# Griffin-style decoder layer on 8 cores: a new order for the first value groups and the loads of x

**Profiler page.** The page is one execution under the profiler, slowest core; times in us unless marked ns, Lnnn a source line. Parts: engine busy times, 40 slices in busy tenths (PEclk is TensorE's granted clock), DMA queues, the critical chain, the costliest instruction groups (busy, mean ns, idle before and its releaser), DMA issues.

```text
span 1582.2 us, 30747 instructions; the slowest of 8 cores (1574.8 to 1582.2 us)
## 1 busy us (share of the span) xinstructions
PE 1522.8 (96%) x10948; PEld 896.7 (57%) x11012; DVE 598.3 (38%) x1060; ACT 560.4 (35%) x1164; POOL 204.5 (13%) x319
## 2 busy tenths in 40 slices
PE   3899999999999999999999999999999999999997
PEld 1455555556666567655555666666666666665443
DVE  2755443565452444354334422222222222222243
ACT  2655665675565355543233311111111111111222
POOL 0001000342441011111110000001001001011000
PEclk9999999999999999999999999999999999999999
DMA  8832631458777988989796263443434434547772
GB/s 208 256 118 37 111 68 28 121 131 171 169 176 150 197 139 143 155 158 182 131 154 108 45 129 61 75 66 63 79 61 71 71 60 71 90 68 140 157 256 87
DMA packets 69026, 188.27 MB, mean 119 GB/s; under 512 B 12144, under 2 KB 22640, under 8 KB 64112
## 3 DMA queue, kind: packets, MB, share of 16 engines
q0 software_dynamic: 39824, 118.51, 46.1%
q1 hardware_dynamic: 29056, 67.78, 13.3%
HBM read 278.86 MB, written 22.54 MB: 190 GB/s over the span
## 4 chain that ended last, share of the span: by engine, by line
PE 89%; DMA 4%; DVE 2%; ACT 2%; issue 2%; POOL 0%; DVEq 0%; ACTq 0%; SPq 0%; POOLq 0%
PE dps L669 83%; DMA xt<-x 2%; DMA wu<-wt 1%; PE dps L736 1%; DMA wu<-w_outt 1%; ACT xs L986 1%; PE pu L958 1%; PE asc L669 0%; PE aav L669 0%; PE sav L669 0%; PE ssc L842 0%; DVE xs L1278 0%; PE st L747 0%; PE st L748 0%; PE pos L953 0%
## 5 line engine op out<-in xcount | busy, mean ns | idle before, releaser
L669 PE MATMUL dps<-hT,wu 128*128 128x384 bf16 (+2 forms) x5369 | 922.7, 327 | 3.2 <-DVE qT L1335 0.9
L669 PEld LDWEIGHTS dps<-hT,wu 128*128 128x128 bf16 x5376 | 515.7, 98 | 349.0 <-issue 8.6
L1187 ACT ACTIVATE gt<-dps,cols 128x384 f32<-128x384 f32 x144 | 83.6, 580 | 464.3 <-PE dps L669 464.3
L1628 POOL DMA_DIRECT2D wu<-wt x136 | 73.9, 545 | 925.6 <-PE dps L669 849.8
L1540 DVE SCALAR_TENSOR_TENSOR tt<-gt,dps 128x384 f32<-128x384 f32 x96 | 53.4, 556 | 262.1 <-PE dps L669 262.1
L669 PE MATMUL dps<-wu,merged 128*128 128x512 bf16 x564 | 124.2, 379 | 3.7 <-DMA wu<-w_outt 2.1
L669 PEld LDWEIGHTS dps<-wu,merged 128*128 128x128 bf16 x576 | 56.2, 98 | 71.6 <-issue 4.7
L1538 DVE SCALAR_TENSOR_TENSOR acc<-gt,dps 128x384 f32<-128x384 f32 x48 | 26.7, 556 | 145.6 <-PE dps L669 145.6
L669 PE MATMUL dps<-wu,hT 128*128 128x512 bf16 x275 | 65.1, 388 | 6.1 <-DVE hT L1296 3.3
L669 PE MATMUL dps<-aconv,wu 128*128 128x384 bf16 x384 | 70.2, 326 | 0.0
L669 PE MATMUL dps<-ob,wu 128*128 128x384 bf16 x384 | 70.2, 326 | 0.0
(11 more groups left out here) (208 smaller groups left out, 1543.0 us busy)
## 6 DMA issues: line engine op xcount, KB each, us to landing
wu<-wt POOLq DMA_DIRECT2D x136, 512.0 KB, 6.9
wu<-w_proj POOLq DMA_DIRECT2D x48, 256.0 KB, 5.7
xt<-x SPq DMA_DIRECT2D x9, 1024.0 KB, 12.4
xr<-x SPq DMA_DIRECT2D x9, 1024.0 KB, 10.2
xt<-xprev SPq DMA_DIRECT2D x8, 1024.0 KB, 6.1
S0f<-shgrn SPq DMA_DIRECT2D x32, 256.0 KB, 4.2
hgrn_s<-S0f SPq DMA_DIRECT2D x32, 256.0 KB, 3.3
wu<-w_kv POOLq DMA_DIRECT2D x16, 512.0 KB, 10.9
```

What stands on the lines that cost most here:

```text
L669: ins = e.matmul(out=out, lhsT=l, rhs=r, start=(i == 0), stop=(i == n - 1))
L1187: e.activation(out=gt[n % 2], in_=dps[bank_of[d_no[s]]][:, 0:384], func=AF.Tanh, scale=0.5, bias=cols[:, C_BGATE + i * 16 + f:C_BGATE + i ...
L1628: e.dma_start(out=view, in_=src).then_inc(sem, 16)
```

**Old kernel.**

- median of 3 runs: 1721.12 us (1580.58, 1721.12, 1726.34)
- profiled execution, its own time: 1583.79 us
- its span (slowest core): 1582.2 us; the cores 1574.8 to 1582.2 us
- TensorE busy: 1522.8 us, 96%
- VectorE / ScalarE / GpSimd busy: 598.3 / 560.4 / 204.5 us
- DMA: 188.27 MB, mean 119 GB/s
- chain that ended last: PE 89%, DMA 4%, DVE 2%, ACT 2%, issue 2%

**Reference program.**

```python
h = rmsnorm(x, g_pre)                       # x: (tokens, 2048)
proj = h @ w_in                             # to 3 conv parts, hq, hf, hi, hog, aq, a_silu, gates
# A) u = c_val*sigmoid(c_glu) -> causal depthwise conv, width 31 -> LayerNorm -> silu, * silu(c_silu)
# B) f = lb+(1-lb)*sigmoid(hf); v = hi        hi: the "value" columns
#    S = diag(f) S + k v ; o = q S, chunkwise; rmsnorm(o)*silu(hog)
# C) softmax(aq mk^T) mv * silu(a_silu)
merged = gt0*(a@w_conv_out) + gt1*(b@w_hgrn_out) + gt2*(c@w_attn_out)
y = rmsnorm(x + merged @ w_out, g_final)
```

**Modification.** The steps ahead of the F groups get a new order. TensorE first runs small matmuls on constants into a bank that nobody reads ("warm"). The first three value groups are cut into quarters of four matmuls, one for each weight unit, and lie in three banks (the third is a bank that is otherwise used later), so that their quarters can be interleaved with the transposes of tiles 0 to 3. From the fourth value group on, the transposes of the next tile stand in the middle of a group instead of ahead of it. Transposes signal after each half, and VectorE multiplies each half of the first nine tiles by itself, with a semaphore for each. ScalarE's norm of tile j + 2 stands ahead of its copy of V(0, j), where it was tile j + 3. SyncE no longer waits for three weight units before it loads the third x tile.

```diff
-    put("NA", 0)
-    put("NA", 1)
-    put("NT", 0)
-    for j in range(9):
+    for j in range(3):
+        put("NA", j)
+        put("NT", j)
+    put("VS")
+    put("NA", 3)
+    put("V", 0, 0)
+    put("V", 0, 1)
+    put("NT", 3)
+    put("NA", 4)
+    put("V", 0, 2)
+    for j in range(3, 9):
+        put("NA", j + 2)
+        put("V", 0, j)
         put("NT", j + 1)
-        put("NA", 2 if j == 0 else j + 3)
-        put("V", 0, j)
-        if j == 0:
-            put("NA", 3)
-        if j == 8:
-            put("I")
+    put("I")
+    put("NA", 11)
...
+        def warm(n):
+            for _ in range(n):
+                e.matmul(out=idle[:, 0:P], lhsT=zero_bf, rhs=ones_bf, start=True, stop=True)
+
+        def turn(i):
+            e.wait_ge(nx_dve, i + 1)
+            if i >= 2:
+                e.wait_ge(ne_dve, i - 1)
+            for k in range(KC):
+                ins = e.transpose(out=tp[i % 2][:, k, :], in_=xn[i % 3][:, k * P:(k + 1) * P], identity=ident_bf)
+                if k % 8 == 7:
+                    ins.then_inc(nt_pe, 1)
+
+        def quarter(j, q):
+            key = uses[j][q]
+            w = await_w(e, f_loads[key])
+            w_done[f_loads[key]] = (d_pe, last_use[key] + 1)
+            e.wait_ge(*((nh_dve, j + 1) if q < 2 else (ne_dve, j + 1)))
+            for k in range(4 * q, 4 * q + 4):
+                ins = e.matmul(out=dps[bank_of[j]], lhsT=hT[:, k, TAIL + j * P:TAIL + (j + 1) * P], rhs=w[:, k % 4, :], start=(k == 0), stop=(k == KC - 1))
+            if q == 3:
+                ins.then_inc(d_pe, 1)
...
+            if kind == "VS":
+                warm(64)
+                e.wait_ge(i_dve, 6)
+                turn(0)
+                quarter(0, 0)
+                warm(16)
+                turn(1)
+                quarter(0, 1)
+                quarter(1, 0)
+                quarter(1, 1)
+                warm(8)
+                turn(2)
+                for j, q in ((2, 0), (2, 1), (0, 2), (1, 2), (2, 2), (0, 3), (1, 3)):
+                    quarter(j, q)
+                turn(3)
+                quarter(2, 3)
...
+                if j > 2:
+                    bank(s)
+                    quarter(j, 0)
+                    quarter(j, 1)
+                    turn(j + 1)
+                    quarter(j, 2)
+                    quarter(j, 3)
...
-        e.wait_ge(i_dve, 6)
+        e.wait_ge(i_dve, 5)
...
+                if i < 9:
+                    e.wait_ge(nt_pe, 2 * i + 1)
+                    e.tensor_tensor(out=dst[:, 0:8, :], in0=tp[i % 2][:, 0:8, :], in1=g16[:, 0:8, :].to_broadcast([P, 8, P]), op=ALU.mult).then_inc(nh_dve, 1)
+                    e.wait_ge(nt_pe, 2 * i + 2)
+                    e.tensor_tensor(out=dst[:, 8:KC, :], in0=tp[i % 2][:, 8:KC, :], in1=g16[:, 8:KC, :].to_broadcast([P, 8, P]), op=ALU.mult).then_inc(ne_dve, 1)
...
-            if i == 2:
-
-                for u in range(3):
-                    e.wait_ge(w_sem[u], 16)
```

More of the change, by code:

```diff
@@ L434, in build_program @@
             bank_of.append((i - (trio if i < duo else late)) % 3)
+        elif i == 2:
+            bank_of.append(3)
         else:
-            bank_of.append((i - (0 if i < trio else duo)) % 2)
+            bank_of.append((i - (0 if i < 2 else 1 if i < trio else duo)) % 2)
         bank_prev.append(had.get(bank_of[i]))
@@ L536, in build_program @@
         po = st.enter_context(nc.psum_tensor("po", [P, 4, P], F32))[:]
-        for i in range(3):
+        for i in range(2):
             st.enter_context(nc.psum_tensor("over%d" % i, [P, 512], F32))
+        idle = st.enter_context(nc.psum_tensor("idle", [P, 512], F32))[:]
         pss = st.enter_context(nc.psum_tensor("pss", [P, 512], F32))[:]
@@ L544, in build_program @@
         dps.append(st.enter_context(nc.psum_tensor("dps2", [P, 512], F32))[:])
+        dps.append(pss)
         for i in range(2):
@@ L562, in build_program @@
     n_act, nx_dve, ne_dve, nt_pe = S("n_act"), S("nx_dve"), S("ne_dve"), S("nt_pe")
+    nh_dve = S("nh_dve")
     d_pe, v_act, pv_act, f_act, q_dve, pf_act, g_act, g_dve, go_dve = S("d_pe"), S("v_act"), S("pv_act"), S("f_act"), S("q_dve"), S("pf_act"), S("g_act"), S("g_dve"), S("go_dve")
@@ L693, in front @@
         def front(s):
             kind = s[0]
[L695 to L702, removed]
+            if kind == "VS":
[14 more added lines that the diff above has]
+                quarter(2, 3)
+            elif kind == "NT":
+                if s[1] > 9:
+                    turn(s[1])
+            elif kind == "V" and s[1] == 0:
+                j = s[2]
+                if j > 2:
[5 more added lines that the diff above has]
+                    quarter(j, 3)
@@ L705, in front @@
                 out = bank(s)
-                if hb == 0:
-                    e.wait_ge(ne_dve, j + 1)
                 group(out, [(hT[:, k, TAIL + j * P:TAIL + (j + 1) * P], w_of(s, k // 4)[:, k % 4, :]) for k in range(KC)]).then_inc(d_pe, 1)
@@ L984, in front @@
                 if i >= 3:
-                    e.wait_ge(nt_pe, i - 2)
+                    e.wait_ge(nt_pe, 2 * i - 4)
                 e.activation(out=xn[i % 3], in_=xt[i % 3], func=AF.Square, accum_out=g3[:, 0:1]).then_inc(n_act, 1)
@@ L1292, in front @@
                 dst = hT[:, :, TAIL + i * P:TAIL + (i + 1) * P] if i < 9 else hTp[:, :, (i - 9) * P:(i - 8) * P]
-                e.wait_ge(nt_pe, i + 1)
                 if i == 0:
                     e.wait_ge(cols_in, 16)
-                e.tensor_tensor(out=dst, in0=tp[i % 2], in1=g16.to_broadcast([P, KC, P]), op=ALU.mult).then_inc(ne_dve, 1)
+                if i < 9:
[3 more added lines that the diff above has]
+                    e.tensor_tensor(out=dst[:, 8:KC, :], in0=tp[i % 2][:, 8:KC, :], in1=g16[:, 8:KC, :].to_broadcast([P, 8, P]), op=ALU.mult).then_inc(ne_dve, 1)
+                else:
+                    e.wait_ge(nt_pe, 2 * i + 2)
+                    e.tensor_tensor(out=dst, in0=tp[i % 2], in1=g16.to_broadcast([P, KC, P]), op=ALU.mult).then_inc(ne_dve, 1)
                 if i == 16:
```

**Forecast.** TensorE was taken to bound the kernel except before the first F group, where loads of x do; about 7 us of earlier transfers plus 1 us of short waits gave 8 us less, 1713 us from the median, range 1568 to 1723 us.

**Outcome.** Change in run time: +0.33%.

The changed kernel takes 1.0033 times the time of the kernel before (95% interval 1.0022 to 1.0044), that is about 5.2 us more; its median is 1588.4 us. Executions in which one die ran slower than the other at a lower clock (from 1607 us up) are left out of every ratio and mean here; that is why the median before, 1721.12 us, is no yardstick, and the other executions of that kernel, 1580.6 to 1587.1 us with a median near 1583 us, are. The profiled execution took 1588.36 us.

The account below looks back on a forecast made before the run.

Parts of the forecast that it names:

- 8 us less: Whole kernel: about 8 us gained ahead of the first F group should remain at the end; from the median, 1713 us.
- within 2%: Whole kernel: the case that the time changes by at most 2% either way; chance 0.84.
- TensorE is not the limit ahead of the first F group; the loads of x are.: Before the first F group at 77.87 us: TensorE waits 26.5 us for normalized tiles, behind which stand loads of x.
- The transfers up to the ninth tile end about 7 us earlier.: Loads ahead of the F groups: 4 us from 38 to 48 us and 2.7 us from 12 to 26 us.
- The hole from 38 to 48 us: DMA engines busy only 0.59 of this time, so it holds 0.4 x 10 = 4 us of transfer to gain.
- The other 2.7 us: Loads from 12 to 26 us: 169 GB/s against the usual 210 GB/s, a lack of 2.7 us.
- The second and third value groups no longer cost time of their own.: Ahead of the F groups: these groups stood behind the third tile and would stop costing time; no separate size given.
- Of the short waits, 1 us is gained.: TensorE near 60 to 70 us: of 3.7 us of short waits, 1 us counted as gained.
- From the F groups on the work is the same and TensorE stays full, so 8 us should remain.: From the first F group to the end: unchanged work, TensorE full, about 8 us of gain kept.
- The other side: Head: weight loads starve first x tiles, later tiles keep the old rate, small matmuls and waits cost 3 us; 1724 us.

**Why the prediction was wrong.**

The forecast was 8 us less, whichever of the times of before one starts from (1580.58 or 1721.12 us); the kernel became 5.2 us slower. The measured median of 1588.4 us lies inside the stated range of 1568 to 1723 us only since that range was made wide enough for both. That it stayed within 2% came true as well, but 8 us less would also have been within 2%.

**The main cause.** The 8 us were to come from the head of the kernel, the stretch up to the first F group, and the head gained nothing: in the mean of the eight cores the first F group starts at 74.4 us instead of 74.5, and the span behind it is 3.5 us longer. In the head two things cancel. The new order of the loads is worth 3.3 us: with the old wait of the loads put back alone, the first F group came at 77.7 us. But that kernel, with the loads of before and the new order of steps, is 3.2 us later than the kernel before: the new order of steps costs what the loads give. In it ScalarE squares the fifth x tile at 44.4 us instead of 36.4, behind value copies, so its buffer comes free later and the load of the eighth tile is issued at 48.5 us instead of 41.0. Behind the head, two side effects cost about 3 us. First, ScalarE makes its first F eviction later, 4.9 instead of 2.9 us behind the first F group, which costs 2.0 to 2.2 us on each core up to the third PV group. The norm of tile 11 now stands right ahead of that eviction; putting this one norm back gave 1.3 us of it, and the ratio 1.0021 instead of 1.0033. Second, giving the third value group a bank of its own shifts the parity of all groups behind it, and the first group of the stretch with three banks wants the bank that was filled just before: 0.8 to 1.0 us near 152 to 158 us on every core, gone when the parity was put back (ratio 1.0026). The intervals of these ratios overlap with that of the changed kernel; it is the waits in the traces of all cores, and the mean span over all executions (1582.0 us changed, 1580.4 and 1581.0 us with the one and the other put back), that show the two gains. With the norms three tiles ahead again and the parity put back, and loads, quarters and halves kept, two executions took 1583.0 and 1583.6 us against 1583.03 us of the kernel before. Not all of this is repair: the norms ahead also brought the first F group 1.0 us earlier.

**"TensorE is not the limit ahead of the first F group; the loads of x are."** Right as to TensorE, and half of the truth as to the loads: with the old wait of the loads put back in the changed kernel, the first F group came 3.3 us later. In the changed kernel no core starts it less than 20.1 us behind the landing of tile 7, and three start it at just that. But when an x buffer comes free for the next load hangs on ScalarE's order of steps, which the change moved too.

**"The transfers up to the ninth tile end about 7 us earlier."** Wrong in size, and the step that failed first. It was worked out from the windows of one core, the slowest. The hole from 38 to 48 us, 4 of the 7 us, was there on that core alone: its transfers were busy for a share of 0.59, on the seven others for 0.92 to 1.01. The other 2.7 us came from a low rate from 12 to 26 us, where the share was 0.89 already, so there was little idle time to gain. The rate did rise there, from 182 to 246 GB/s in the mean of the cores, but from 38 to 48 us it fell from 259 to 189. The slowest core gained 5.8 us. In the mean of the cores the ninth tile came 1.9 us earlier, and the eighth 2.2 us later (52.9 instead of 50.7 us). The eighth is the one that counts in the changed kernel, since VectorE scales it ahead of the half tile that TensorE waits for. Its load needs the buffer of the fifth tile, which is squared at 37.7 us in the mean, behind value copies, though it landed at 35.3; before it was squared on landing, at 36.4. So the load is issued at 41.8 us against 41.0 before. It then takes 11.1 instead of 9.7 us, beside two weight loads that are issued 2 us earlier than before and land at 45.2 and 51.4 us instead of 51.9 and 58.5. The Trainium skill says in "DMA: Bandwidth & Descriptors", section "Issuing engines are not separate DMA queues", that transfers from different issuing engines run on the same 16 DMA engines and interleave. The traces agree: beside x, the fourth weight unit lands at 34.8 us instead of 25.0, so loading side by side mostly changes whose turn it is.

**"The second and third value groups no longer cost time of their own."** True and without worth: on the slowest core TensorE had finished the third at 39.3 instead of 47.7 us and later stood idle. On that core it was idle 4.22 us from 55 us on, waiting for half of tile 6 (the seventh tile), and over the cores 1.2 to 5.9 us. On the four cores with over 4 us of it the clock then stood at its lower level of 1.2 GHz for 3.4 to 6.8 us. Eight matmuls of 512 columns took 3.57 us there and 1.89 us at 2.4 GHz. Small matmuls in the gap kept the clock up and brought such a late core back from 22.5 to 23.0 us behind tile 7 (the eighth) to 20.1; but filling it helped only the late cores and delayed the others, and that kernel measured 1.0045. The Trainium skill, "TensorE: Matmul & The Clock Gate", section "HAM oscillation — how this bites in real kernels", tells of a kernel whose matmuls start cold behind each wait for a DMA; by that rule these four cores lose time after the gap as well as in it, and the trace agrees.

**"Of the short waits, 1 us is gained."** Wrong: new ones came. With the norms two tiles ahead of each value copy, a group can't start before the copy of the group two before it (0.6 us), a square and sum (2.7), a scaling (1.3) and a half tile (1.2) have gone by, 5.8 us in all. TensorE has about 4.7 us of work in between and waits 1.0 to 1.5 us at 41, 45 and 65 to 72 us (0.6 us at the first place on one core). With the norms three ahead the last was gone on all cores and the second down to 0.4 us at most; but the first F group came just 1.0 us earlier, because tile 7 then was the limit.

**"From the F groups on the work is the same and TensorE stays full, so 8 us should remain."** Wrong. The work is the same, but the state in which ScalarE and the banks are handed over is not; this is the 3 us of the main cause. The forecast put this at nothing: it never looked at which norm stands ahead of the first F eviction, nor counted the banks on to the next stretch.

**The other side, "the weight loads starve the first x tiles; small matmuls and waits cost 3 us".** The direction is what happened, by other means. The first two x tiles were not starved (7.5 and 17.0 us, before 7.3 and 17.0), and on the slowest core nearly all small matmuls run in time in which TensorE had waited before; order and banks cost the 3 us.

**What stays open.** In the profiled executions the slowest core lost 4.6 us and the mean core 3.4; over all executions that count, the slowest core stands 4.7 us above the mean one instead of 3.8. The low clock on the late cores would widen this distance, but that was not shown apart. On core 6 some 3 us more were lost between 240 and 320 us, where TensorE waited 2.0 us for VectorE's W instead of 0.3 and the clock was low for 3.4 us. It was not tried whether this follows from the change. Of the 2.0 us behind the first F group, 0.6 to 0.7 us did not come back with the norm of tile 11, nor with the norms of tiles 9 and 10 as well. In the traces of all cores ScalarE's first F eviction then waits for coefficients that VectorE computes behind tile 9, whose transposes now stand in the middle of the last value group; no run put these transposes back. And the 3.2 us that the new order of steps costs in the head were not split between the late buffer and TensorE's short waits for half tiles.

**What to carry to other kernels.**

Before you turn idle time on one core into a gain, look at the same stretch on the other cores: a hole of the slowest core alone is worth at most the distance to the next one. Follow a reordered head to the place where its last step hands over: which operation now stands ahead of the next stage's first eviction on each in-order engine, and which bank each later group gets. Filling an engine earlier is worth nothing until the load that it waits for next comes earlier too; ask which buffer that load waits for, and which engine's step sets that buffer free. Try each half of a change alone: here the new loads gave 3.3 us and the new order of steps took 3.2.

**What the runs showed of the hardware.**

A late tile cost twice here. In the changed kernel cores 0, 5 and 6 idled 4.2 to 5.9 us for it and cores 1, 4 and 7 1.4 to 2.3 us. Tile 7 landed 2.8 to 4.0 us apart on the two groups of cores, and the first F group started 5.5 to 6.5 us apart (77.1 to 77.7 against 71.3 to 71.5 us); the first group of cores ran on the lower clock for 6.8 us in between, and held at the higher one such a core needed 2.4 to 2.9 us less. And a rate in a short window told little of the last landing: core 6 moved 47% more per microsecond from 12 to 26 us (248 against 169 GB/s), 12% more from 2 to 58 us, and the mean of the eight cores 5% more.
